# Mixture-of-experts stage of a two-layer latent block: 96 tokens a job in three groups on four column groups of TensorE, weights unsplit in full precision, six ring slots

### What does this kernel compute?

```python
def swiglu(h, wg, wu, wd):
    return (jax.nn.silu(h @ wg) * (h @ wu)) @ wd

def moe_swiglu(h, router, wg, wu, wd):
    logits = (h @ router).astype(jnp.float32)
    top_v, top_i = lax.top_k(logits, TOP_K)
    w = jax.nn.softmax(top_v, axis=-1).astype(h.dtype)
    out = jnp.zeros_like(h)
    for e in range(N_EXPERTS):
        we = jnp.sum(jnp.where(top_i == e, w, 0.0), axis=-1, keepdims=True)
        out = out + we * swiglu(h, wg[e], wu[e], wd[e])
    return out
```

### What does the change do?

- A job has up to 96 tokens, in three groups of 32. An expert with more than 96 gets a further job, with more than 192 two; up to five in all.
- The weights are not split. Each matmul takes them in float32 straight from the ring's slot, with the 32 tokens of a group as the stationary side on 32 columns of the array. Four such matmuls, on the four column groups, take different weight columns (512 or 384 hidden columns each in gate and up, 256 output columns each in down).
- A job has 24 items: gate, up for the first 2048 hidden columns, gate, up for the other 1536, then down. The bytes of a job are the same.
- The ring has six slots in this stage, each with a semaphore of its own; a slot comes free when the matmuls of its item have ended.
- The results stand as 32 tokens by four column ranges on the 128 partitions; turning the hidden values and the scatter (by four row groups) are written for that.

```diff
-EC = FE // 512
+STREAMS = 4
+EW = (512, 384)
+EB = tuple(w // P for w in EW)
+TG = 32
+NG = 3
+CAP = TG * NG
 NE = 8
-NJ = NE + 3
+NOVER = 5
+NJ = NE + NOVER
...
+        moe_items = [(kind, part, i) for kind, part in (("g", 0), ("u", 0), ("g", 1), ("u", 1), ("d", 0), ("d", 1)) for i in range(4)]
+        NI = len(moe_items)
+        NSM = 6
...
             def expert(e, j):
-                for m in range(3 * EC):
+                for m in range(NI):
                     if isinstance(j, int) and m < NS:
-                        slot_free(N_STATIC + m - NS)
+                        slot_free(max(i for i in range(N_STATIC) if i % NS == m))
+                    elif isinstance(j, int) and m < NSM:
+                        sp.wait_ge(pe_done.sem, pe_done.count("logits"))
                     else:
-                        sp.wait_ge(X["lo"], j * NU + (2 * (m - NS) + 2))
-                    src = a["w_exp"][e, m] if isinstance(e, int) else a["w_exp"][bass.ds(e, 1), m, :, :].rearrange("e p n -> p (e n)")
-                    sp.dma_start(slot(N_STATIC + m), src).then_inc(ring_full[(N_STATIC + m) % NS], 16)
+                        sp.wait_ge(X["used"], ended(j, m - NSM))
+                    n = item_cols(m)
+                    src = a["w_exp"][e, m, :, 0:n] if isinstance(e, int) else a["w_exp"][bass.ds(e, 1), m, :, 0:n].rearrange("e p n -> p (e n)")
+                    sp.dma_start(moe_slot(m)[:, 0:n], src).then_inc(moe_full[m % NSM], 16)
...
                     def scatter(j):
 
                         pe.wait_ge(X["yc"], j * 2 + 2)
-                        pe.wait_ge(X["xl"], j * 2 + 2)
-                        for g in range(4):
-                            for k in range(2):
-                                kk_ = 2 * g + k
-                                ins = mm(bank[4 + g][:, 256 * k:256 * k + 256], m_y[:, P * kk_:P * kk_ + P], m_GwT)
-                            ins.then_inc(X["sc"], 1)
+                        for b in range(2):
+                            for g in range(NG):
+                                for s in range(STREAMS):
+                                    rows = slice(TG * s, TG * s + TG)
+                                    ins = mm(bank[3 + s][:, 256 * b:256 * b + 256], m_y[rows, g, P * b:P * b + P], m_GwT[rows, g, :],
+                                             start=(g == 0), stop=(g == NG - 1), tile_position=(TG * s, 0))
+                        ins.then_inc(X["sc"], 1)
...
+                    def widened(first_bank, part, i, w):
+
+                        n = EW[part]
+                        for k in (2 * i, 2 * i + 1):
+                            for g in range(NG):
+                                for s in range(STREAMS):
+                                    at = (STREAMS * (k % 2) + s) * n
+                                    ins = mm(bank[first_bank + g][TG * s:TG * s + TG, 0:n], m_xg[:, k, TG * g:TG * g + TG], w[:, at:at + n],
+                                             start=(k == 0), stop=(k == KT - 1), tile_position=(0, TG * s), skip_group_check=True)
+                        ins.then_inc(X["used"], 1)
+
+                    def narrowed(part, i, w):
+
+                        for b in range(EB[part]):
+                            n = EB[part] * i + b + (STREAMS * EB[0] if part else 0)
+                            for g in range(NG):
+                                for s in range(STREAMS):
+                                    ins = mm(out_bank(g)[TG * s:TG * s + TG, :], m_hT[:, n, TG * g:TG * g + TG], w[:, D * b + 256 * s:D * b + 256 * s + 256],
+                                             start=(n == 0 and g != 1), stop=(n == FE // P - 1), tile_position=(0, TG * s), skip_group_check=True)
+                        ins.then_inc(X["used"], 1)
...
-                        def parts(o_, x_hi, x_lo, wh, wl, first, last):
-
-                            mm(o_, x_hi, wh, start=first, stop=False)
-                            mm(o_, x_hi, wl, start=False, stop=False)
-                            return mm(o_, x_lo, wh, start=False, stop=last)
...
-                            for half in range(2):
-                                u = unit(kind, c, half)
-                                act.wait_ge(X["wused"], count(j, u))
-                                act.activation(w_hi[:, u % WB, :], slot(i)[:, UNIT * half:UNIT * half + UNIT], ACT.Copy).then_inc(X["hi"], 1)
...
-                            dve.wait_ge(X["hi"], count(j, u))
-                            dve.tensor_tensor(w_lo[:, u % WB, :], slot(N_STATIC + m)[:, UNIT * half:UNIT * half + UNIT],
-                                              w_hi[:, u % WB, :].bitcast(f32), ALU.subtract).then_inc(X["lo"], 1)
```

More of the change, by code:

```diff
@@ L199, in build @@
         sb("kept", KT * T + MOE_F32)
-        w_hi, w_lo = (ctx.enter_context(nc.sbuf_tensor(n_, [P, WB, UNIT], f32r)) for n_ in ("w_hi", "w_lo"))
-        xg_hi, xg_lo = (ctx.enter_context(nc.sbuf_tensor(n_, [P, KT, P], f32r)) for n_ in ("xg_hi", "xg_lo"))
-        hT_hi, hT_lo = (ctx.enter_context(nc.sbuf_tensor(n_, [P, 2, 4, P], f32r)) for n_ in ("hT_hi", "hT_lo"))
+        moe_ring = sb("moe_ring", 3 * SLOT)
         psum = ctx.enter_context(nc.psum_tensor("psum", [P, 8 * 512], f32))
@@ L217, in build @@
         x_stored, vf_stored, vf_loaded, out_stored = (sem(n) for n in ("x_stored", "vf_stored", "vf_loaded", "out_stored"))
-        X = {n: sem("moe_" + n) for n in ("key", "key2", "gat", "xg", "gt", "gtc", "silu", "act", "tr", "trc", "trl", "yc", "xl", "hi", "lo", "wused", "sc", "add", "zero")}
+        X = {n: sem("moe_" + n) for n in ("key", "key2", "gat", "xg", "gt", "gtc", "silu", "act", "tr", "trc", "yc", "used", "sc", "add")}
+        moe_full = [sem(f"moe_full{i}") for i in range(6)]
         def C(name, *dims):
@@ L329, in down_parts, with item_cols, moe_slot, ended @@
             return R["dn_w"][:, BLOCK * (i % 2):BLOCK * (i % 2) + w_], ring_lo[:, at:at + w_], ring[:, at:at + w_]
[L331 to L344, removed]
+        moe_items = [(kind, part, i) for kind, part in (("g", 0), ("u", 0), ("g", 1), ("u", 1), ("d", 0), ("d", 1)) for i in range(4)]
+        NI = len(moe_items)
+        NSM = 6
+        def item_cols(m):
+            kind, part, _ = moe_items[m]
+            return 2 * STREAMS * EW[part] if kind != "d" else EB[part] * D
+        def moe_slot(m):
+            m %= NSM
+            return slot(m) if m < NS else moe_ring[:, SLOT * (m - NS):SLOT * (m - NS) + SLOT]
+        def ended(j, m):
+            return j * NI + (m + 2)
         taken = [0]
@@ L454, in build @@
         M = {}
-        for n_, w_ in [("htok", 2048), ("sil", 1024), ("hid", 1024), ("G", 256), ("Gw", 256), ("GwT", 256),
-                       ("y", 1024), ("rt", 512)]:
+        for n_, w_ in [("htok", 2048), ("sil", NG * 512), ("hid", NG * 512), ("G", 2 * CAP), ("Gw", 2 * NG * P), ("GwT", NG * 256),
+                       ("y", NG * 256), ("xg", KT * CAP), ("hT", FE // P * CAP), ("rt", 512)]:
             M[n_] = (o, w_)
@@ L460, in build @@
         m_htok = wk(*M["htok"], 2)
-        m_sil = wk(*M["sil"], 2)
-        m_hid = wk(*M["hid"], 2)
+        m_sil = wk(*M["sil"], NG)
+        m_hid = wk(*M["hid"], NG)
         m_G = wk(*M["G"], 2)
-        m_Gw = wk(*M["Gw"], 2)
-        m_GwT = wk(*M["GwT"])
-        m_y = wk(*M["y"])
+        m_Gw = wk(*M["Gw"], 2, NG)
+        m_GwT = wk(*M["GwT"], NG)
+        m_y = wk(*M["y"], NG)
+        m_xg = wk(*M["xg"], KT)
+        m_hT = wk(*M["hT"], FE // P)
         rt = wk(*M["rt"])
+        out_bank = lambda g: bank[6 + g // 2][:, 256 * (g % 2):256 * (g % 2) + 256]
         block = ctx.enter_context(nc.Block())
@@ L499, in _ @@
             sp.wait_ge(dve_done.sem, dve_done.count("ctrl"))
-            more = sp.value_load(ctrl[0:1, NJ:NJ + 1], min_val=0, max_val=3)
+            more = sp.value_load(ctrl[0:1, NJ:NJ + 1], min_val=0, max_val=NOVER)
             with sp.If(more > 0):
@@ L986, in _ @@
                     rmask = rt[:, 0:16].rearrange("p (t e) -> p t e", t=2)
-                    mm(bank[0][:, 0:8], C("before"), rmask[:, 0, :]).then_inc(X["wused"], 1)
-                    mm(bank[0][:, 8:16], C("before"), rmask[:, 1, :], stop=False).then_inc(X["wused"], 1)
-                    mm(bank[0][:, 8:16], C("ones"), rmask[:, 0, :], start=False).then_inc(X["wused"], 1)
+                    mm(bank[0][:, 0:8], C("before"), rmask[:, 0, :])
+                    mm(bank[0][:, 8:16], C("before"), rmask[:, 1, :], stop=False)
+                    mm(bank[0][:, 8:16], C("ones"), rmask[:, 0, :], start=False)
                     mm(bank[0][:, 16:24], C("ones"), rmask[:, 0, :], stop=False)
@@ L997, in _, with gather @@
                     jobs_here = pe.value_load(ctrl[0:1, NJ + 1:NJ + 2], min_val=NE, max_val=NJ)
[L999 to L1007, removed]
+                    def gather(j):
+                        pe.wait_ge(X["key"], j + 1)
+                        for k in range(KT):
+                            o_ = bank[k // 4][:, CAP * (k % 4):CAP * (k % 4) + CAP]
```

(226 more changed lines are left out.)

55 lines of the change are left out of this document (5 added, 50 removed).

### Where does the old version spend its time?

How to read it: one execution, slowest core, us unless ns; L and a number is a source line. 1 busy time by engine, 2 the same in 40 slices (tenths; PEclk the granted TensorE clock), 3 DMA queues, 4 the chain that set the end, 5 groups by cost and what they waited for, 6 DMA issues and landing times.

```text
span 2803.5 us, 58318 instructions
## 1 busy us (share of the span) xinstructions
PE 2565.6 (92%) x25342; PEld 2087.3 (74%) x25342; DVE 1678.1 (60%) x2301; ACT 1405.1 (50%) x1805; POOL 387.8 (14%) x349
## 2 busy tenths in 40 slices
PE   6987988899899989888688898799999999999998
PEld 3765888666577767576477788588888888888887
DVE  3374666523422230356455544688888888888887
ACT  3335555412322231344455433477777777777775
POOL 1320544200000014250244300000000000000000
PEclk8997999999999999999799998799999999999999
DMA  7432000032244433320000043498989989898986
GB/s 287 163 127 88 4 4 4 26 120 92 76 180 179 157 127 109 135 105 23 17 4 4 4 173 121 170 370 332 364 339 349 355 331 373 332 373 327 366 338 235
DMA packets 37993, 510.53 MB, mean 182 GB/s; under 512 B 4384, under 2 KB 5664, under 8 KB 5920
## 3 DMA queue, kind: packets, MB, share of 16 engines
q1 hardware_dynamic: 35888, 492.88, 46.6%
q10 hardware_dynamic: 1440, 12.54, 1.1%
q0 software_dynamic: 464, 2.10, 0.2%
HBM read 503.31 MB, written 4.19 MB: 181 GB/s over the span
## 4 chain that ended last, share of the span: by engine, by line
PE 84%; DVE 8%; ACT 4%; issue 2%; DMA 1%; POOL 0%; ACTq 0%; DVEq 0%; POOLq 0%
PE psum L521 83%; ACT work L1099 2%; DMA co<-in_consts 1%; PE psum L1038 1%; DVE rstd L1613 1%; DVE w_lo L1974 1%; DVE hbuf L1556 1%; ACT w_hi L1484 1%; PE psum L657 1%; DVE work L1711 1%; DVE work L1779 1%; DVE small L1631 0%; DVE proj L1606 0%; ACT L1099 0%; ACT L1484 0%
## 5 line engine op out<-in xcount | busy, mean ns | idle before, releaser
L1974 DVE TENSOR_TENSOR w_lo<-ring,w_hi 128x2048 fp32r<-128x2048 f32 x336 | 767.1, 2291 | 125.2 <-ACT w_hi L1484 123.1
L1484 ACT ACTIVATE w_hi<-ring 128x2048 fp32r<-128x2048 f32 x336 | 642.7, 1917 | 178.1 <-PE psum L521 157.0
L521 PE MATMUL psum<-work 64*64 64x64 f32 (+5 forms) x12820 | 513.3, 235 | 102.8 <-DVE work L1779 19.3
L1099 ACT ACTIVATE work<-psum 128x512 f32<-128x512 f32 (+2 forms) x564 | 228.3, 418 | 748.7 <-PE psum L521 731.9
L521 PEld LDWEIGHTS psum<-work 64*64 64x64 f32 (+3 forms) x12820 | 440.1, 138 | 158.6 <-issue 58.1
L521 PE MATMUL psum<-w_hi,xg_hi 128*128 128x512 f32 x896 | 357.6, 399 | 9.0 <-DVE w_lo L1974 9.0
L521 PE MATMUL psum<-w_hi,xg_lo 128*128 128x512 f32 x896 | 350.9, 392 | 0.0
L521 PE MATMUL psum<-w_lo,xg_hi 128*128 128x512 f32 x896 | 350.4, 391 | 0.0
L521 PE MATMUL psum<-gu_h_hi,gu_w 128*128 128x512 f32 x704 | 220.6, 395 | 12.0 <-ACT gu_h_hi L1099 10.4
L521 PE MATMUL psum<-in_h,in_w 128*128 128x512 f32 (+1 forms) x960 | 212.9, 380 | 18.4 <-ACT in_h L1099 10.7
L521 PEld LDWEIGHTS psum<-in_h,in_w 128*128 128x128 f32 x960 | 170.0, 195 | 57.0 <-ACT in_h L1099 11.5
(11 more groups left out here) (208 smaller groups left out, 3720.1 us busy)
## 6 DMA issues: line engine op xcount, KB each, us to landing
ring<-in_w_exp SPq DMA_DIRECT2D x168, 2048.0 KB, 8.7
ring<-in_w_mod SPq DMA_DIRECT2D x24, 2048.0 KB, 7.8
ring<-in_w_mrg SPq DMA_DIRECT2D x16, 1536.0 KB, 6.7
ring<-in_w_gu SPq DMA_DIRECT2D x11, 2048.0 KB, 8.0
ring<-in_w_in SPq DMA_DIRECT2D x10, 2048.0 KB, 7.8
ring<-in_w_dn SPq DMA_DIRECT2D x8, 1408.0 KB, 6.0
ring<-in_w_out SPq DMA_DIRECT2D x4, 2048.0 KB, 7.9
work<-in_x ACTq DMA_DIRECT2D x2, 2048.0 KB, 12.4
```

Source lines behind the costliest of these rows:

```text
L521: return pe.matmul(o_, lhsT, rhs, start=start, stop=stop, **kw)
L1099: act_done.done(act.activation(o_, i_, f, **kw), *key)
L1484: act.activation(w_hi[:, u % WB, :], slot(i)[:, UNIT * half:UNIT * half + UNIT], ACT.Copy).then_inc(X["hi"], 1)
L1974: dve.tensor_tensor(w_lo[:, u % WB, :], slot(N_STATIC + m)[:, UNIT * half:UNIT * half + UNIT], w_hi[:, u % WB, :].bitcast(f32), ALU.subtra ...
```

### What were the times without the change?

| | before |
|---|---|
| median of 3 runs | 2793.76 us (2793.24 to 2797.46) |
| profiled execution | 2805.42 us, span 2803.5 us |
| TensorE matmuls | 2565.6 us busy, 92% |
| VectorE | 1678.1 us busy, 60% |
| ScalarE | 1405.1 us busy, 50% |
| bytes moved | 510.53 MB, mean 182 GB/s |
| transfers of expert weights | 168 of 2048 KB |
| chain that ended last, TensorE's share | 84% |

### What happened to the run time?

The edit hardly moved the run time (-0.46%).

| | after |
|---|---|
| median of 7 runs | 2782.81 us (2778.03 to 2788.12) |
| before, on the same chips | 2797.46 us (2793.24 to 2799.05) |
| ratio to before | 0.9954, 95% interval 0.9942 to 0.9966 |
| profiled execution | span 2786.3 us |

The kernel is faster by 0.46% by the ratio, some 13 us (the two medians are 14.7 us apart); 60 us had been forecast. Eight jobs ran, as before: the transfers of expert weights are 192, 24 for each.

The account below looks back on a forecast made before the run. TensorE was taken to bound the expert stage. From 2793.8 us, 48 came off the eight jobs and 12 off the first job's start, giving 2734 us; range 2695 to 2785, faster 0.84, same 0.03, slower 0.13.

Parts of the forecast that it names:

- The price of the new products: Expert stage on TensorE: full-precision products, four side by side, at 0.222 us each in long runs, 112 us a job.
- The gain ahead of the first job: Start of the expert stage: the first job starts without the split, from 1768 instead of 1781 us, 12 us gained.
- The transfers: Expert stage: transfers must bring 44.0 MB in 120 us, 367 GB/s, which six slots should allow with little room left.
- No ninth job: Expert stage: an expert with more than 96 tokens would add a job of 120 us, giving 2855 us; chance one in ten.
- the lesser dangers: Expert stage: products at 0.24 us, or transfers held at 350 GB/s, would only bring the time back to about 2785.
- The stop goes. That is 120 us a job: Expert stage: the stop at each job's start for splitting first weights vanishes; 120 us a job, 48 us less over eight.
- the 2.7 of the sum: Start of each job: the stop's share of the 10.7 us outside the matmuls, with some 8 us staying.
- gather, scatter and turning: Each job of the expert stage, outside the products: these were to stay at some 8 us.

### Why was the prediction wrong?

The forecast was 2734 us: 48 us off the expert stage (eight jobs of 120 us instead of 126) and 12 us off its start. 2782.81 us were measured. The direction was right, the size was not.

- **The price of the new products: near.** Four products of 32 columns, side by side, were expected at 0.222 us for 512 columns each. An item of 24 takes 5.18 us, 0.216 us each; the four column groups do run at once. The 0.229 us that the forecast read for the old products is a mean over 88 records of which 16 belong to the scatter; the items alone give 16.37 / 72 = 0.227 us, 0.7 us a job less.
- **The gain ahead of the first job: the number came out, in part by luck.** The first weight product was expected 12 us earlier, at 1768 us, as the end of a gather of 3.8 us from 1764.54 with no split of weights behind it. It starts at 1768.67 instead of 1781.34 us, but the gather, now one piece, took 7.7 us and began 3.6 us earlier. From the start of the gather to the first product 9.1 us were gained; the rest lies ahead of it, and 1.9 of that ahead of everything that was changed.
- **The transfers: right.** They were expected to bring 367 GB/s with six slots. Where TensorE did not stop they brought 371 GB/s, and TensorE never waited for them.
- **No ninth job: right.** The danger of an expert with more than 96 tokens did not come true. One of the lesser dangers was added up wrongly: products at 0.24 us, said to bring the time back to 2785 us, would be 504 x 0.24 + 8 = 129 us a job, so some 2805 us by the forecast's own terms.
- **"The stop goes. That is 120 us a job": here it failed.** The stop at each job's start, for splitting the first weights, did go. Another came in its place, which the forecast did not count at all: the jump back to the top of TensorE's loop. The branch lasts 6.1 us where it lasted 0.2 us, so TensorE stands still for 5.0 us at each of seven boundaries and then starts at the half clock (granted clock 0.50 in the 5.2 us behind one stop, 28 matmul starts instead of 52). A job took 126.4 us instead of 120, and before it had taken 126.0. The stop that went had been overrated besides: with one job in the body, the kernel before has 0.85 us between the last start of a job and the first of the next, where 0.23 is due, so 0.6 us were to be had there and not the 2.7 of the sum. The 120 us came out near all the same once the branch was gone (119.05 us), but by two misses that cancel: the products came to 109.1 us instead of 112, and gather, scatter and turning to 9.9 us (3.7, 2.8 and 3.4) instead of 8.

The main cause of the measured outcome: the loop body on TensorE outgrew what is kept of the program. A reduced-precision matmul is one load of weights and one matmul in the trace, a full-precision one two of each, so 504 of the first (1008 instructions) became 720 of the second (2880), the body grew from about 1230 to 3110 instructions, and the jump back over it cost some 7.5 us a time in the traces, 7.2 by the medians. That took back 50 us of a gain of 64. With TensorE's eight jobs written out, so that no branch is taken, the changed kernel took 2732.67 us, and a job 119.05 us. With two jobs in the loop's body, so three branches for seven, it took 2753.0 us, and a job took 119.05 us where no branch lay ahead of it and 125.5 to 126.5 where one did. And the kernel before, with two jobs in its loop body (about 2450 instructions) and the same work, got branches of 6 us and more too and took 2806.44 us for 2796.88. The prediction counted columns and never instructions; the diff showed the number of matmuls in the body (504 to 720), and the trace of before showed two records for each matmul in float32, and both stood beside the prediction.

The Trainium skill, page "Runtime: NRT & Kernel Launch", section "Instruction fetch mechanics", says that TensorE holds 128 KiB of its program, 2048 instructions, brought in by blocks of 16 KiB, and that a taken branch whose target is outside the current window of two such blocks has to wait until the target has been fetched. The traces agree with the wait and with the size of 2048: bodies of 2450 and 3110 instructions branch in 6 us, with instructions brought in all through the stage. They do not agree with a window of two blocks, 512 instructions: the body of 1230 branches in 0.2 us and brings in 5 packets in the whole stage, so here what TensorE could jump back to was more than that. Where exactly between 1230 and 2450 the border lies, no run here shows.

The cost of a branch is the stop, 5.0 us in the changed kernel, and the slow start: the first two items of a job take 10.41 us where no branch is taken, 13.3 us behind the first branch, 12.9 behind the second and 12.4 to 12.5 behind the last four. Over seven branches the stops come to 35 us and the slow starts to 16, of the 52 us by which the stage is longer than with the jobs written out. No run took one of the two away alone. The stop is what is left of the branch when the matmuls queued before it have started: 1.0 us of them in the changed kernel, 3.8 us in the kernel before with two jobs in the body, where a branch cost 4.0 us in all.

### What carries over to other kernels?

Count the instructions of a loop's body on each engine before making them smaller and more. If the body is too long to be kept, the branch lasts some 6 us, of which the work still queued hides a part, and a slow start follows: 7.5 us in all in the changed kernel, 4.0 in the kernel before with two jobs in its body. Write the iterations out where their number is known, or put several in one body, which divides the cost where the body is too long anyhow; where one job still fitted, two jobs in the body made the kernel 9.6 us slower. A chain of waits that shows "issue" at the same place in every round, with all other engines done, points to the program itself: look at the queue that carries instructions.

### What did the runs show of the hardware?

- A taken branch on TensorE lasted 0.21 to 0.24 us over a body of about 1230 instructions, and 5.9 to 7.8 us over bodies of 2450, 3110 and twice 3110. So it did not grow with the body once that was too long.
- Behind the start of such a branch the matmuls queued before it still started, 17 of 512 columns (the last 3.76 us after the branch began) or 20 of 256 columns (0.98 us).
- Straight code is brought in without a stop: 96 packets of 16 KB in the written-out kernel's stage, and TensorE busy for 119.50 of 119.50 us.
- Behind each stop of 5 us the granted clock was at its half level for a few us, and behind a gap of 2.51 us between starts, in the kernel before with two jobs in the body, it was 0.61 over 3.4 us; behind the gap of 0.85 us in the kernel before it stayed at 1.00.
- Full-precision products on four column groups keep the pace of reduced-precision ones on the whole array, column for column: 0.216 us against 0.227 us for 512 columns, and a job has 504 times 512 columns in both forms.
